# Output gates of a recurrence projected token by token and multiplied before the transpose

**Profiler page.** One profiled execution on the slowest core, in us unless ns is written; L12 is line 12 of the kernel. 1 busy time (PEld: TensorE's weight loads), 2 busy tenths in 40 slices (PEclk: granted clock), 3 DMA queues, 4 the chain that ended last, 5 costly groups with the idle time before them and its releaser, 6 DMA issues.

```text
span 1328.9 us, 19359 instructions; the slowest of 8 cores (1321.8 to 1328.9 us)
## 1 busy us (share of the span) xinstructions
PE 1255.1 (94%) x7744; PEld 623.8 (47%) x7744; DVE 757.2 (57%) x1227; ACT 564.2 (42%) x1008; POOL 265.2 (20%) x253
## 2 busy tenths in 40 slices
PE   5999999788989689899999999999999999999997
PEld 2445555445454354444444444444444444444443
DVE  6760111377878742544444446997446647464588
ACT  3556777648585634722222224771321120213232
POOL 0006340041514330034444432000000000000000
PEclk9999999999989889899999999999999999999999
DMA  9701030002020430853443316516052212310022
GB/s 200 225 1 56 30 51 17 1 16 33 2 32 9 81 87 2 145 132 71 80 81 75 68 64 164 138 27 101 0 94 34 32 32 35 60 33 0 32 111 111
DMA packets 43374, 85.18 MB, mean 64 GB/s; under 512 B 2706, under 2 KB 25618, under 8 KB 42260
## 3 DMA queue, kind: packets, MB, share of 16 engines
q0 software_dynamic: 30480, 39.85, 19.9%
q1 hardware_dynamic: 12804, 44.09, 9.9%
HBM read 110.67 MB, written 13.11 MB: 93 GB/s over the span
## 4 chain that ended last, share of the span: by engine, by line
PE 80%; DVE 8%; ACT 7%; DMA 3%; issue 2%; POOL 1%; SPq 0%; DVEq 0%; ACTq 0%; POOLq 0%
PE pp L1080 17%; PE pp L1091 16%; PE pp L1041 13%; PE pp L1046 6%; PE pp L859 5%; PE pp L778 4%; PE pp L747 3%; ACT big L1101 3%; PE pp L1063 3%; PE pp L775 2%; PE pp L790 2%; PE pp L856 2%; ACT big L1195 2%; PE pp L751 2%; DVE big L1378 2%
## 5 line engine op out<-in xcount | busy, mean ns | idle before, releaser
L1101 ACT ACTIVATE big<-pp 128x512 f32<-128x512 f32 (+5 forms) x614 | 387.4, 652 | 660.8 <-PE pp L1080 264.9
L1378 DVE TENSOR_TENSOR big<-pp,big 128x512 f32<-128x512 f32 (+2 forms) x496 | 322.0, 655 | 315.3 <-PE pp L1046 134.5
L1080 PE MATMUL pp<-big 128*128 128x512 bf16 x1024 | 224.0, 379 | 0.3 <-ACT big L1101 0.3
L1091 PE MATMUL pp<-big 128*128 128x512 bf16 x1024 | 222.5, 379 | 0.0
L1041 PE MATMUL pp<-big 128*128 128x512 bf16 x768 | 182.8, 381 | 1.2 <-ACT big L1101 1.2
L1091 PEld LDWEIGHTS pp<-big 128*128 128x128 bf16 x1024 | 100.2, 98 | 120.9
L1080 PEld LDWEIGHTS pp<-big 128*128 128x128 bf16 x1024 | 99.7, 98 | 118.4 <-ACT big L1101 0.5
L859 PE MATMUL pp<-big 128*128 128x512 bf16 x512 | 122.0, 389 | 7.7 <-ACT big L1101 7.7
L1041 PEld LDWEIGHTS pp<-big 128*128 128x128 bf16 x768 | 75.3, 98 | 92.4 <-issue 2.5
L1046 PE MATMUL pp<-big 128*128 128x512 bf16 x384 | 98.9, 380 | 0.0
L655 POOL TENSOR_TENSOR big<-big 128x512 bf16<-128x512 f32 (+1 forms) x64 | 71.2, 1135 | 73.9 <-DVE big L1475 73.7
(11 more groups left out here) (114 smaller groups left out, 1258.1 us busy)
## 6 DMA issues: line engine op xcount, KB each, us to landing
big<-x SPq DMA_DIRECT2D x32, 512.0 KB, 10.6
big<-w_ff POOLq DMA_DIRECT2D x16, 1024.0 KB, 9.3
y<-big SPq DMA_DIRECT2D x25, 512.0 KB, 2.6
big<-w_mg POOLq DMA_DIRECT2D x8, 768.0 KB, 7.8
big<-y SPq DMA_DIRECT2D x9, 512.0 KB, 16.4
big<-w_hgs POOLq DMA_DIRECT2D x16, 256.0 KB, 4.2
big<-nab SPq DMA_DIRECT2D x8, 448.0 KB, 3.4
big<-w_na POOLq DMA_DIRECT2D x3, 1024.0 KB, 13.8
```

The costliest lines, as they stand in the source:

```text
L1080: pe.go(e.matmul(out=bk, lhsT=w1[g % 2][:, kc, fb * 128:(fb + 1) * 128], rhs=x1T[:, kc, tb * 512:(tb + 1) * 512], start=(kc == 0), stop=(k ...
L1091: pe.go(e.matmul(out=bk, lhsT=hT[g_ % 3][:, fb, i * 128:(i + 1) * 128], rhs=w2[g_ % 3][:, fb, hf * 512:(hf + 1) * 512], start=(g_ == g and ...
L1101: act.go(e.activation(out=out, in_=in_, func=func, scale=scale), s)
L1378: dve.go(e.tensor_tensor(out=out, in0=in0, in1=in1, op=op), s)
```

**Old kernel.**

| what | value |
|---|---|
| time, median of 3 runs | 1331.23 us (1329.99 to 1332.93) |
| profiled execution | 1329.92 us; span of its slowest core 1328.9 us |
| PE busy | 1255.1 us, 94% |
| VectorE (DVE) busy | 757.2 us, 57% |
| ScalarE (ACT) busy | 564.2 us, 42% |
| GpSimd (POOL) busy | 265.2 us, 20% |
| chain that ended last | PE 80%, DVE 8%, ACT 7%, DMA 3% |

**Task.**

```python
def hgrn2_bidirectional(hq, hi, hog, hf_fwd, hf_bwd, lb_fwd, lb_bwd, norm_g):
    ...
    o = hgrn2_scan(q, k_f, v, g_f) + flip(hgrn2_scan(flip(q), flip(k_b), flip(v), flip(g_b)))
    o = o * lax.rsqrt(jnp.mean(jnp.square(o), axis=-1, keepdims=True) + RMS_EPS)
    o = o.reshape(B, S, HG_V) * norm_g * jax.nn.silu(hog.astype(f32))
    return o.astype(hi.dtype)
```

**Modification.** The gate projection now has the tokens on the partitions: a batch of four token tiles fills one bank with 32 matmuls of 128 columns, token tile as weights. ScalarE's SiLU writes it to `sog`, and GpSimd multiplies `sog` by the norm weight, which is now broadcast over the partitions. `hg_on` multiplies each tile by its root and by `sog` in one operation and writes bf16; the turn is in bf16, and ScalarE empties bank 5 by a copy in place of VectorE's `hg_y`. Waits on `v_y3` become waits on `a_y3`.

```diff
...
-        sogT = hp.alloc([128, T], F32)
+        sog = hp.alloc([128, 16, 128], F32)
...
-        on = hz.alloc([128, 4, 128], F32)
+        yt = hz.alloc([128, 4, 128], BF16)
+        hgn = hz.alloc([128, 512], F32)
...
+        def hg_batch(b):
+
+            return (6 - 2 * b, 7 - 2 * b, 8 + 2 * b, 9 + 2 * b)
...
-            sp.dma(hgn, hgn_d, d_const)
+            sp.dma(hgn, hgn_d.to_broadcast([128, 512]), d_const)
...
+                for b in range(4):
+                    pool.wait_ge(d_const, 64)
+                    pool.wait_ge(a_hge, hg_index(HGO, h, b) + 1)
+                    pool.go(e.tensor_tensor(out=sog[:, 4 * b:4 * b + 4, :], in0=sog[:, 4 * b:4 * b + 4, :],
+                                            in1=hgn[:, h * 128:(h + 1) * 128].unsqueeze(1).to_broadcast([128, 4, 128]),
+                                            op=ALU.mult), g_sog)
+                if h < 3:
                     load_w(HGO, h + 1)
...
+                if kind == HGO:
+                    for q, i in enumerate(hg_batch(n)):
+                        for kc in range(8):
+                            pe.go(e.matmul(out=bk[:, q * 128:(q + 1) * 128], lhsT=x0T[:, kc, i * 128:(i + 1) * 128],
+                                           rhs=whs[HGO][:, kc, :], start=(kc == 0), stop=(kc == 7)),
+                                  p_hgw if q == 3 and kc == 7 else None)
+                    return
...
-                    pe.go(e.transpose(out=bank(5)[:, q * 128:(q + 1) * 128], in_=on[:, q, :], identity=ident),
+                    pe.go(e.transpose(out=bank(5).bitcast(BF16)[:, q * 128:(q + 1) * 128], in_=yt[:, q, :], identity=identb),
...
                 elif kind == HGO:
-                    act.wait_ge(v_y3, 4 * h)
-                    copy(Q(sogT, n), bk, a_hge, func=AF.Silu)
+                    act.wait_ge(v_on, 4 * (h - 1) + n + 1)
+                    copy(sog[:, 4 * n:4 * n + 4, :].rearrange("p a n -> p (a n)"), bk, a_hge, func=AF.Silu)
...
+            def hg_y(h, b):
+                act.wait_ge(p_yT, 4 * h + b + 1)
+                copy(hg_cols(y_hgT[:, h, :], b), bank(5).bitcast(BF16)[:, 0:512].rearrange("p (s n) -> p s n", s=2), a_y3)
...
                     hg_E(h + 1, 0, 0)
                     hg_E(h + 1, 1, 1)
+                    hg_y(h, 0)
                     hg_X(h + 1, 1, 0)
                     hg_sq(h, 2)
                     hg_rms(h, 2)
+                    hg_y(h, 1)
...
-                tt(on, bank(6 + b % 2).rearrange("p (s n) -> p s n", s=4), rsd[B % 2].unsqueeze(2).to_broadcast([128, 4, 128]),
-                   ALU.mult, v_on)
-
-            def hg_y(h, b):
-                dve.wait_ge(p_yT, 4 * h + b + 1)
-                dve.wait_ge(a_hge, hg_index(HGO, h, 3) + 1)
-                dve.go(e.scalar_tensor_tensor(out=hg_cols(y_hgT[:, h, :], b),
-                                              in0=bank(5).rearrange("p (s n) -> p s n", s=2), scalar=hgn[:, h:h + 1],
-                                              in1=hg_cols(sogT, b), op0=ALU.mult, op1=ALU.mult), v_y3)
+                dve.wait_ge(g_sog, B + 1)
+                for q in range(4):
+                    dve.go(e.scalar_tensor_tensor(out=yt[:, q, :], in0=bank(6 + b % 2)[:, q * 128:(q + 1) * 128],
+                                                  scalar=rsd[B % 2][:, q:q + 1], in1=sog[:, 4 * b + q, :], op0=ALU.mult,
+                                                  op1=ALU.mult), v_on if q == 3 else None)
...
```

More of the change, by code:

```diff
@@ L196, in build_program @@
     lbl_d = din("lbl", [128, 16])
-    hgn_d = din("hgn", [128, 4])
+    hgn_d = din("hgn", [1, 512])
     lnpT_d = din("lnpT", [128, 48])
@@ L223, in build_program @@
         nomv = cb.alloc([128, 8], F32)
-        hgn = cb.alloc([128, 4], F32)
         identb = cb.alloc([128, 128], BF16)
@@ L356, in build_program @@
         p_T, a_T, p_kv, v_R, g_S = (sem(n) for n in ("p_T", "a_T", "p_kv", "v_R", "g_S"))
-        p_A, v_At, p_o, a_sq, a_rl1, a_rsd, v_on, p_yT, v_y3 = (sem(n) for n in (
-            "p_A", "v_At", "p_o", "a_sq", "a_rl1", "a_rsd", "v_on", "p_yT", "v_y3"))
+        p_A, v_At, p_o, a_sq, a_rl1, a_rsd, v_on, p_yT, a_y3 = (sem(n) for n in (
+            "p_A", "v_At", "p_o", "a_sq", "a_rl1", "a_rsd", "v_on", "p_yT", "a_y3"))
+        g_sog = sem("g_sog")
         d_wkv, d_wmq, d_mem = [sem("d_wk"), sem("d_wv")], sem("d_wmq"), [sem("d_mem0"), sem("d_mem1")]
@@ L557, in sp_program @@
             sp.wait_ge(p_ms, 32)
-            sp.wait_ge(v_y3, 16)
+            sp.wait_ge(a_y3, 16)
             for i in range(6):
@@ L865, in hg_T @@
                 if b == 0:
-                    pe.wait_ge(v_y3, 4 * h - 2)
+                    pe.wait_ge(a_y3, 4 * h - 2)
                 elif b == 2 and h >= 1:
-                    pe.wait_ge(v_y3, 4 * h)
+                    pe.wait_ge(a_y3, 4 * h)
                 else:
@@ L946, in hg_yT @@
                 else:
-                    pe.wait_ge(v_y3, 4 * h + b)
+                    pe.wait_ge(a_y3, 4 * h + b)
                 for q in range(4):
-                    pe.go(e.transpose(out=bank(5)[:, q * 128:(q + 1) * 128], in_=on[:, q, :], identity=ident),
+                    pe.go(e.transpose(out=bank(5).bitcast(BF16)[:, q * 128:(q + 1) * 128], in_=yt[:, q, :], identity=identb),
                           p_yT if q == 3 else None)
@@ L1016, in pe_program @@
             pe.wait_ge(v_on, 16)
-            pe.wait_ge(v_y3, 16)
+            pe.wait_ge(a_y3, 16)
             pe.wait_ge(g_one2, 1)
@@ L1256, in act_program @@
                         hg_ktok(h, x[1])
+                    elif x[0] == "yT":
+                        hg_y(h - 1, x[1])
                     elif x[0] == "p" and (x[1] != HGO or h == 3):
@@ L1283, in act_program @@
                             hg_evict("mq", h, n)
+                            if n == 9:
+                                hg_y(h, 0)
                         hg_sq(h, b)
                         hg_rms(h, b)
+                        if b == 2:
+                            hg_y(h, 1)
             def mem_exp(k):
@@ L1296, in mem_evict @@
                      bank(6 + t % 2).bitcast(BF16).rearrange("p (a b) -> p a b", a=4), a_ymT)
+            hg_y(3, 2)
+            hg_y(3, 3)
             for k in range(4):
@@ L1514, in dve_program @@
                         hg_kt(h, 0, 1)
-                    if h >= 1 and s in (1, 2):
-                        hg_y(h - 1, s + 1)
                     if s in ((3, 4) if h >= 1 else (5, 6)):
@@ L1531, in dve_program @@
                     if m == 5:
-                        hg_y(h, 0)
                         if more:
@@ L1535, in dve_program @@
                         hg_on(h, 1)
-                    if m == 6:
-                        hg_y(h, 1)
                     if more and m == 7:
@@ L1540, in dve_program @@
                 hg_on(h, 2)
-            hg_y(3, 2)
             hg_on(3, 3)
-            hg_y(3, 3)
             for o in range(32):
@@ L1710, in _prep_shared @@
     sh["lbl"] = f(lbl)
-    sh["hgn"] = f(f(inp["hg_norm_g"]).reshape(4, 128).T)
+    sh["hgn"] = f(f(inp["hg_norm_g"]).reshape(1, 512))
     sh["lnpT"] = f(sh["lnp"].reshape(6, 8, 128).transpose(2, 0, 1).reshape(128, 48))
```

**Forecast.** TensorE was taken as nearly always busy in the recurrence's second half per head, so waits cost only where it arrives early. -4 + 2.4 + 3 + 5 = +6 us, about 2.5 taken back by idle time: 1334.7 us, range 1327 to 1341.

**Outcome.** Run time went up by 1.1%.

The changed kernel takes 1345.21 us (1344.43 to 1345.59) against 1332.08 (1329.99 to 1333.26): a ratio of 1.0106, 95% interval 1.0087 to 1.0125, 13 us slower. The forecast was 1334.7 us with a range up to 1341, so the sign was right and the size was not.

A forecast was written before the change was run, and what follows sets the result against it.

The forecast's parts named there:

- Slower, with waits as the reason: Whole kernel: new waits outweigh the savings on TensorE; slower by over 0.2% given a chance of 0.48.
- the wait for the gate product: First normalizing of a head needs the gate eviction (0.53 us) and GpSimd's product (1.27): 1 us a head, three heads.
- two scans and a mask absorb most: After a head's first normalizing: these absorb most of its delay, leaving 1 us a head for three heads.
- The start of normalizing: First normalizing, at 373.37 before, moves to 376.0, as it now needs the gate eviction and GpSimd's product.
- the normalizing even: VectorE: four operations of 0.26 us replace one of 0.66, but its gate pass goes: even or a little better.
- The late emptying of bank 5 by ScalarE: Second turn of a head waits while ScalarE runs two exponentials first: 1.6 us a head, 5 us in all.
- The gate matmuls of 128 columns: TensorE's gate groups, 32 matmuls in place of eight of 512 columns: 0.15 us more each, 16 x 0.15 = 2.4 us.
- The turns in bf16: TensorE's four turns a batch take about 0.4 us in place of 0.63: 16 x 0.25 = 4 us less.
- Idle time elsewhere takes back about 2.5: Idle time outside the priced terms absorbs about 2.5 us of the +6 us sum, giving 1334.7 us.
- the sum's 6: All priced terms together: -4 (turns) + 2.4 (gate matmuls) + 3 (gate wait) + 5 (bank 5 emptying) = +6 us.

**Why the prediction was right in sign and wrong in size.**

The main cause: VectorE's normalizing waits for a gate product that GpSimd finishes late, and GpSimd's making of it slows VectorE's key product (the next head's keys times their decays) and scans. Both push back the masking of the scores that stands behind them in VectorE's queue, and TensorE's output matmuls idle 12.2 us for these masks, 0.8 before, and run in part at half clock after. With bank 5 emptied by VectorE instead of ScalarE, this alone is worth some 13 us: 1341.4 and 1343.2 us with wait and product, 1328.8 with neither (and without the gate in the result).

Point by point:

- Slower, with waits as the reason: right. The forecast of 1334.7 us priced the wait for the gate product at 1 us a head, on the ground that "two scans and a mask absorb most". That step failed. The start of normalizing was told well: 2.6 us later was forecast, 2.8 measured (13.7 us after the head's first score matmul against 10.9). But next to nothing absorbed it. In the second head the sixth mask came 3.96 us late and TensorE idled 3.98: 2.8 from the wait, 1.7 from the key product and the scans, 0.5 from normalizing itself (1.13 us in four operations, 0.66 in one), less 0.96 of slack before that mask. The forecast called the normalizing even, as VectorE's gate pass goes, but that pass stood behind the sixth mask (at 381.06 us, the mask at 378.98).
- What the forecast left out is GpSimd beside VectorE. The key product took 1.85 us in place of 1.21 and two scans 3.41 in place of 2.33, 1.7 us in the second head. With the normalizing freed of its wait but the product still made, these became 2.25 and 4.43, and TensorE still waited 7.8 us for masks; with the product left out, 2.7. The Trainium skill (page "SBUF — State Buffer", section "SBUF: two separate sides") says that GpSimd and VectorE share a port pair which the first to start holds for its whole instruction, and that a VectorE operation with two inputs in SBUF contends for it with a GpSimd operation that reads SBUF. The trace agrees in the main: with the wait gone and the product still made, four products, a key product and two scans, 4 x 1.26 + 1.21 + 2.33 = 8.6 us if done singly, took 7.8 us side by side, so all but 0.8 us of it one after the other. Normalizing, one of whose inputs is in PSUM, took 1.13 us beside the products of the changed kernel and 1.10 to 1.13 where none were made.
- The lower clock had no term in the sum. After the 3.98 us of idling TensorE's granted clock was 0.50, the 1.2 GHz level, for the next 4.9 us, and 16 matmuls of 256 columns took 3.60 us in place of 1.92. The kernel before has slow stretches as well, so it is the difference that counts: over the first three heads' periods, each from one head's first score matmul to the next head's, the granted clock of the middle core (the median of eight) was 0.94 before and 0.90 after. In the pair with VectorE emptying bank 5, wait and product made TensorE idle 8.7 us more over these periods (37.0 against 28.3) and busy 4.2 us more with the same matmuls (158.5 against 154.3).
- The late emptying of bank 5 by ScalarE, behind two exponentials, was forecast at 1.6 us a head and 5 us in all. The mechanism was right and mis-sized: with the gate wait and the product both away, ScalarE's emptying costs 10 us (1339.1 us, 1328.8 with VectorE emptying). The second batch's emptying, which the sum left out, stands behind squares and roots: with only the first batch's moved ahead of the exponentials the kernel still took 1338.5 us, and in its third head the turn of the next keys waited 2.39 us for the second batch's.
- The two don't add up. Late masks cost some 13 us and late emptying 10, each alone; together 16 (1345.2 less 1328.8), since a TensorE that waits for masks comes late to the turn, which then waits 0.7 us for ScalarE in place of 11.4. So removing either alone brings some 3 us (emptying given to VectorE, 1341.4 and 1343.2) or 6 (no wait, no product, 1339.1), and a single removal would have misled about the cause. In what share the wait and GpSimd's slowing of VectorE make up the 13 us of time is open. Without the wait the kernel took 1338.6 us, and 7.8 us of waiting for masks was left; without the product it took 1337.6 us with 2.7, and the turns waited 7.2 us for ScalarE instead.
- The gate matmuls of 128 columns were forecast to cost 2.4 us. A group of 32 took 1.95 us against 1.89 for eight of 512 columns, so 1 us over sixteen groups, and with both waits gone, wide matmuls were no faster (1330.8 us against 1328.8). The Trainium skill (page "TensorE: Matmul & The Clock Gate", section "Wait — 56ns, not 53.3ns?") gives 55.6 ns from start to start at 128 columns and 2.4 GHz. By it 32 would take an estimated 1.8 us, and the trace, with the last one's tail in its 1.95 us, agrees.
- The turns in bf16 were forecast to save 4 us. Alone, in the kernel before, they saved about 2 (1329.1 us, ratio 0.9984, interval 0.9971 to 0.9997); part of TensorE's shorter work there became waiting.
- "Idle time elsewhere takes back about 2.5" of the sum's 6: TensorE's waits at the turns did fall, from 8.3 to 5.5 us (middle core), but with the 12 us of waiting for masks its idle time in the recurrence rose from 44.3 to 53.4 us.

**What to carry to other kernels.**

Before an operation gets a new input from another engine, follow that input back through the other engine's queue and put its time beside what stands behind the operation in its own queue: a mask was late because a normalizing ahead of it was. Work moved to an idle engine isn't free if it shares something with the engine that it relieves, and it is worth looking at which of its neighbours' operations run beside it. Where two waits hide each other, take both away once, then put each back alone.

**What was not expected of the hardware.**

- GpSimd's multiply of two tensors in SBUF and VectorE's operations with two SBUF inputs slowed each other: with the normalizing freed of its wait and the product still made, 1.26 us of GpSimd became 1.94 (four in 7.76), a key product of 1.21 us became 2.25, two scans of 2.33 us became 4.43.
- 32 matmuls of 128 columns, each with weights of its own, took 1.95 us, and eight of 512 columns 1.89: four times the weight loads cost 0.06 us.
